# A two-layer decode and prefill step: the first column pair of the first projection in plain matmul units, and intermediate rows stored in memory by chunk and partition

## The edit

The first pair is computed as eight plain units (four blocks of 272 rows, two column tiles), each accumulating 24 matmuls over the full depth; four of these units are placed between transposes. ScalarE copies their results out. The sums of activation blocks are formed for the second pair, in blocks of 272 rows rather than by row tile, and the second pair has an order of products of its own. The fourth activation sum is made on GpSimd after the first pair. The input tiles have three buffers in place of four. The rotary passes of the first pair come after the second pair's combinations. In memory, the projected rows lie by head, chunk and partition (q and k 1 KB per partition and chunk, v and gate together 4 KB), the sample rows in tensors of their own; the gated rows of both layers lie by chunk and partition. Each store of the projection is now two transfers per tile, the prompt part in pieces of 128 elements; retention loads a chunk with three transfers in place of four.

```diff
-def phase_heads(nc, sb, ps, sem, A, out):
+def phase_heads(nc, sb, ps, sem, A, qk_out, vg_out):
...
-    XB, TP = 4, 3
+    XB, TP = 3, 3
     ORDER = (0, 1, 2, 3, 4, 5, 6)
-    ORDER_0 = (0, 2, 5, 1, 4, 3, 6)
+    ORDER_1 = (0, 2, 5, 3, 1, 4, 6)
     A11, S2, A12, S3, S1, A22, S4 = range(7)
+    A21 = S4
...
-        cos, sin = sb(ctx, "y1cos", [P, T], F32), sb(ctx, "y1sin", [P, T], F32)
-        junk = cos
...
+                        if kind == "rope":
+                            chunks, rows = (x[bass.ds(u, 1), ..., j, :] for x in qk_out)
+                        else:
+                            at = (0 if kind == "copy" else 4) + 2 * s + j
+                            chunks, rows = (x[bass.ds(v - kinds.index(kind) // 2, 1), ..., at, :] for x in vg_out)
+                        sp.dma_start(chunks.rearrange("o c p t -> p (o c) t"),
+                                     C[s][:, j, 0:SEQ].rearrange("p (c t) -> p c t", t=P)).then_inc(stored[s], 16)
+                        sp.dma_start(rows.rearrange("o p t -> p (o t)"), C[s][:, j, SEQ:T]).then_inc(stored[s], 16)
 
                 def pair(v, s, kind, prev, first, last):
...
+                        pe.wait_ge(*((xa, t - TP + 1) if t - TP < NH else (s2_raw, t - TP - NH + 1)))
                     pe.wait_ge(normed, t + 1)
                     for k in range(KD):
...
+                def unit(b, j):
+
+                    n, h, i = 2 * b + j, b // 2, b % 2
+                    pe.wait_ge(w_low, j + 1)
+                    pe.wait_ge(x22 if h else xa, NH if i else HB // P + 1)
+                    if n >= 2:
+                        pe.wait_ge(taken, n - 1)
+                    for kk in range(KD):
+                        half, k = kk // KH, kk % KH
+                        idx = (A21, A22)[half] if h else (A11, A12)[half]
+                        for p, (w, x) in enumerate(((first_hi, xh), (first_hi, xl), (first_lo, xh))):
+                            last = nc.tensor.matmul(bank[:, n % 2, 0:HB], w[:, 2 * j + half, k, :],
+                                                    x[:, idx, k, i * HB:(i + 1) * HB],
+                                                    start=(kk == 0 and p == 0), stop=(kk == KD - 1 and p == 2))
+                    last.then_inc(units, 1)
+
                 def first_pair():
-                    operand = {A11: xa, A12: xa, A22: x22, S1: xs1, S2: xs2, S3: xs3, S4: xs4}
-
-                    def product(idx, i):
-                        weights(0, idx)
-                        pe.wait_ge(operand[idx], NH if i else HB // P + 1)
-                        if idx == A12:
-                            pe.wait_ge(x22, 3)
-                        if idx == A22:
-                            pe.wait_ge(x22, 4)
+                    dma_wait(pe, ident_in, 1)
+                    for t in range(4):
+                        turn(t)
+                    unit(0, 0)
+                    turn(4)
+                    unit(0, 1)
+                    turn(5)
+                    turn(6)
+                    unit(1, 0)
+                    turn(7)
+                    unit(1, 1)
+                    turn(8)
+                    turn(9)
+                    for b in range(2, 4):
+                        for j in range(2):
+                            unit(b, j)
+                    pe.wait_ge(units, 8)
+                    pe.sem_inc(mm, 7)
+
+                def second_pair():
+                    operand = {S1: xs1, S2: xs2, S3: xs3, S4: xs4}
+                    for idx in ORDER_1:
+                        weights(1, idx)
+                        if idx == A11:
+                            pe.wait_ge(taken, 8)
+                            pe.wait_ge(s2_raw, NT - NH)
                         if idx == S2:
-                            pe.wait_ge(x22, 5)
+                            pe.wait_ge(s1_done, 2)
                         if idx == S1:
-                            pe.wait_ge(s1_done, 1)
-                        if idx == S3:
-                            pe.wait_ge(c11, 1)
+                            pe.wait_ge(c11, 2)
                         if idx == S4:
-                            pe.wait_ge(u2_done, 1)
-                        part(0, idx, i, SLOT_0[idx])
-
...
-                def split_next(u, s):
-                    high(u, s, SPLIT)
+                def high_first():
+                    for j in range(2):
+                        act.wait_ge(raw_in, 32)
+                        nc.scalar.activation(first_hi[:, 2 * j:2 * j + 2, :, :],
...
+                    first, second = (A11, A12) if TILES[t][0] == 0 else (A21, A22)
+                    nc.scalar.activation(xh[:, first, :, offs(t)], by_k(t)[:, 0, :, :], ACT.Copy)
+                    nc.scalar.activation(xh[:, second, :, offs(t)], by_k(t)[:, 1, :, :], ACT.Copy).then_inc(x_hi, 1)
                     if TILES[t][0] == 0:
-                        nc.scalar.activation(rawA[:, :, :, offs(t)], by_k(t), ACT.Copy).then_inc(x_raw, 1)
-                        nc.scalar.activation(xh[:, A11:A12 + 1:A12 - A11, :, offs(t)], by_k(t), ACT.Copy).then_inc(x_hi, 1)
-                    else:
-                        nc.scalar.activation(xh[:, A22, :, offs(t)], by_k(t)[:, 1, :, :], ACT.Copy).then_inc(x_hi, 1)
-
-                def high_sums(t):
-                    n = t - NH + 1
-                    for idx, there in ((S3, s3_raw), (S2, s2_raw), (S1, s1_raw)):
-                        act.wait_ge(there, n)
-                        nc.scalar.activation(xh[:, idx, :, offs(t)], xr[:, idx, :, offs(t)], ACT.Copy).then_inc(s_hi, 1)
-                    act.wait_ge(s4_raw, n)
-                    nc.scalar.activation(xh[:, S4, :, offs(t)], xr[:, S4, :, offs(t)], ACT.Copy).then_inc(s4_hi, 1)
+                        nc.scalar.activation(rawA[:, 0, :, offs(t)], by_k(t)[:, 0, :, :], ACT.Copy).then_inc(x_raw, 1)
+
+                def take_unit(n):
+                    b, j = n // 2, n % 2
+                    act.wait_ge(units, n + 1)
+                    nc.scalar.activation(C[0][:, j, b * HB:(b + 1) * HB], bank[:, n % 2, 0:HB], ACT.Copy).then_inc(taken, 1)
+
+                def high_sum(idx, i):
+                    v = (slice(None), idx, slice(None), slice(i * HB, (i + 1) * HB))
+                    nc.scalar.activation(xh[v], xr[v], ACT.Copy).then_inc(s4_hi if idx == S4 else s_hi, 1)
 
                 def save_first(u):
                     act.wait_ge(mm, 7 * u + 1)
...
-                for t in range(NT + 2):
+                for t in range(NT + 1):
                     if t < NT:
                         roots(t)
-                    if 1 <= t <= NT:
+                    if t >= 1:
                         take(t - 1)
-                    if t == XB:
-                        split_next(0, 0)
-                    if t == NH + 4:
-                        save_first(0)
-                    if t >= NH + 2:
-                        high_sums(t - 2)
+                    if t == 2:
+                        high_first()
+                    if t in (6, 7, 8, 9):
+                        take_unit(t - 6)
+                high(1, 1, SPLIT[0:3])
+                take_unit(4)
+                high(1, 1, SPLIT[3:7])
+                act.wait_ge(s3_raw, NT - NH)
+                for i in range(2):
+                    high_sum(S3, i)
+                take_unit(5)
+                act.wait_ge(s2_raw, NT - NH)
+                for i in range(2):
+                    high_sum(S2, i)
+                take_unit(6)
+                for i in range(2):
+                    act.wait_ge(s1_raw, i + 1)
+                    high_sum(S1, i)
+                take_unit(7)
                 over_pairs(act, pair)
                 tanh(PAIRS - 1, 1, 3, 1, 0, c12)
...
             def _(pool):
-                pool.wait_ge(x_raw, NH)
-                for t in range(NH, NT):
-                    n = t - NH + 1
-                    pool.wait_ge(s2_raw, n)
-                    nc.gpsimd.tensor_tensor(xr[:, S4, :, offs(t)], rawA[:, 1, :, offs(t - NH)], xr[:, S2, :, offs(t)],
-                                            ALU.subtract).then_inc(s4_raw, 1)
-                    pool.wait_ge(s4_hi, n)
-                    nc.gpsimd.tensor_tensor(xl[:, S4, :, offs(t)], xr[:, S4, :, offs(t)], xh[:, S4, :, offs(t)],
-                                            ALU.subtract).then_inc(xs4, 1)
+                pool.wait_ge(s2_raw, NT - NH)
+                pool.wait_ge(mm, 7)
+                for i in range(2):
+                    at = slice(i * HB, (i + 1) * HB)
+                    nc.gpsimd.tensor_tensor(xr[:, S4, :, at], rawA[:, 1, :, at], xr[:, S2, :, at], ALU.subtract).then_inc(s4_raw, 1)
+                for i in range(2):
+                    at = slice(i * HB, (i + 1) * HB)
+                    pool.wait_ge(s4_hi, i + 1)
+                    nc.gpsimd.tensor_tensor(xl[:, S4, :, at], xr[:, S4, :, at], xh[:, S4, :, at], ALU.subtract).then_inc(xs4, 1)
 
             @block.vector
...
+                def low_first():
```

(198 more changed lines are left out.)

33 lines of the change are left out of this document (13 added, 20 removed).

## What the kernel has to compute

```python
def retention_layer(h, s0, pos, w_in, head_norm, w_out):      # 4 heads, dk 256, dv 512
    proj = h @ w_in                                            # 1024 -> 6144 columns
    q, k, v, gate = split(proj)                                # 1024, 1024, 2048, 2048 columns
    q = rope(q, pos)
    k = rope(k, pos) * (RET_DK ** -0.5)
    o, s_new = chunked_linear_recurrence(q, k, v, log_a, s0)   # chunks of 128 rows
    o = _rms(o) * head_norm
    return (o * jax.nn.silu(gate)) @ w_out, s_new
...
h = h + retention_layer(rmsnorm(h, ret_norm), ...)
h = h + ssd_layer_full(rmsnorm(h, ssm_norm), ...)              # a Mamba-2 mixer
return rmsnorm(h, final_norm), states
```

## Where the time went without the edit

| | |
|---|---|
| time, median of 3 | 2268.73 us (2264.75 to 2270.7) |
| the profiled execution | 2267.79 us, its span 2266.0 us |
| mean granted clock of TensorE | 0.964 |
| TensorE matmul busy | 2089.3 us (92%), 14126 instructions |
| VectorE busy | 1270.8 us (56%) |
| ScalarE busy | 856.6 us (38%) |
| GpSimd busy | 384.2 us (17%) |
| DMA | 423239 packets, 273.95 MB, 121 GB/s |

### Its profile

How to read it: one execution, slowest core, us unless ns; L and a number is a source line. 1 busy time by engine, 2 the same in 40 slices (tenths; PEclk the granted TensorE clock), 3 DMA queues, 4 the chain that set the end, 5 groups by cost and what they waited for, 6 DMA issues and landing times. The chain is left out here.

```text
span 2266.0 us, 42099 instructions
## 1 busy us (share of the span) xinstructions
PE 2089.3 (92%) x14126; PEld 1897.3 (84%) x14126; DVE 1270.8 (56%) x1912; ACT 856.6 (38%) x1905; POOL 384.2 (17%) x572
## 2 busy tenths in 40 slices
PE   3999999999699997999698999999999999957998
PEld 3999999999467665888498999999999999855886
DVE  7899655666234346323144767685757676663331
ACT  6212212322222234323144545454545445463331
POOL 1000000000122211000001434242433334320000
PEclk8899999999899998999899999999999999988999
DMA  4133233231788798344332333333333332365340
GB/s 146 62 110 111 101 114 96 97 105 68 214 243 253 238 275 293 103 113 131 87 103 61 78 86 90 80 85 79 96 85 82 84 99 76 77 194 155 109 126 28
DMA packets 423239, 273.95 MB, mean 121 GB/s; under 512 B 116433, under 2 KB 389041, under 8 KB 423017
## 3 DMA queue, kind: packets, MB, share of 16 engines
q1 hardware_dynamic: 374902, 242.77, 37.2%
q10 hardware_dynamic: 48144, 28.76, 4.2%
HBM read 184.59 MB, written 86.88 MB: 120 GB/s over the span
## 5 line engine op out<-in xcount | busy, mean ns | idle before, releaser
L1438 PE MATMUL p3acc_ps<-xn2hi,p3whi 128*128 128x272 f32 x1536 | 462.9, 301 | 20.5 <-DVE xn2lo L2152 14.3
L1438 PE MATMUL p3acc_ps<-xn2lo,p3whi 128*128 128x272 f32 x1536 | 447.1, 291 | 0.0
L1438 PE MATMUL p3acc_ps<-xn2hi,p3wlo 128*128 128x272 f32 x1536 | 447.0, 291 | 0.0
L246 PE MATMUL p1ps<-x1hi,w1hi 128*128 128x272 f32 x1344 | 391.3, 291 | 4.2 <-DVE y1out L527 4.2
L246 PE MATMUL p1ps<-x1hi,w1lo 128*128 128x272 f32 x1344 | 390.5, 291 | 0.0
L246 PE MATMUL p1ps<-x1lo,w1hi 128*128 128x272 f32 x1344 | 389.5, 290 | 0.0
L1438 PEld LDWEIGHTS p3acc_ps<-xn2hi,p3whi 128*128 128x128 f32 x1536 | 293.8, 191 | 21.8 <-DVE xn2lo L2152 14.4
L1438 PEld LDWEIGHTS p3acc_ps<-xn2lo,p3whi 128*128 128x128 f32 x1536 | 294.1, 191 | 0.2
L1438 PEld LDWEIGHTS p3acc_ps<-xn2hi,p3wlo 128*128 128x128 f32 x1536 | 293.5, 191 | 0.0
L246 PEld LDWEIGHTS p1ps<-x1hi,w1hi 128*128 128x128 f32 x1344 | 255.8, 190 | 4.4 <-issue 4.4
L246 PEld LDWEIGHTS p1ps<-x1hi,w1lo 128*128 128x128 f32 x1344 | 255.9, 190 | 0.0
(11 more groups left out here) (287 smaller groups left out, 4053.6 us busy)
## 6 DMA issues: line engine op xcount, KB each, us to landing
ret_proj<-y1out SPq DMA_DIRECT2D x48, 544.0 KB, 2.7
w1raw<-in_ret_w_in SPq DMA_DIRECT2D x48, 512.0 KB, 5.0
p3raw<-in_ssm_w_in SPq DMA_DIRECT2D x48, 512.0 KB, 4.4
r_vg<-ret_proj SPq DMA_DIRECT2D x64, 256.0 KB, 3.6
r_sin<-in_state_ret SPq DMA_DIRECT2D x32, 512.0 KB, 5.9
out_ret_sample<-r_sout ACTq DMA_DIRECT2D x32, 512.0 KB, 6.0
s_cr<-sums SPq DMA_DIRECT2D x64, 256.0 KB, 3.3
r_qk<-ret_proj SPq DMA_DIRECT2D x64, 128.0 KB, 2.4
```

The source lines that it names most:

```text
L246: last = nc.tensor.matmul(bank[:, 2 * at + i, 0:HB], w[s][:, idx, k, :], x[:, idx, k, i * HB:(i + 1) * HB], start=(k == 0 and j == 0), sto ...
L1438: last = nc.tensor.matmul(pr_ps[:, n % 2, 0:TB], wt[:, j % 2, k, :], x[:, k, b * TB:(b + 1) * TB], start=(k == 0 and i == 0), stop=(k == K ...
```

## A guess before measuring

VectorE and ScalarE were taken to bound the first 60 us, TensorE the projection after that and nearly retention. 2268.7 - 18 (plain pair, after VectorE's part) - 4 (layout) = 2247 us, range 2231 to 2262.

## Timing with the edit

The edit hardly moved the run time (-0.23%).

| | before | after |
|---|---|---|
| time, median | 2266.32 us (2263.39 to 2270.71, 16 runs) | 2261.25 us (2258.99 to 2266.07, 16 runs) |
| the profiled execution's span | 2266.0 us | 2263.6 us |
| last matmuls of the projection begin | 569.0 us | 562.1 us |
| DMA packets | 423239 | 388682 |

The ratio is 0.9977 (95% interval 0.9971 to 0.9984): 5 us faster, where 22 us were forecast. In the two traces the projection ends 6.9 us earlier and the kernel 2.4 us earlier. The difference between these two figures belongs to single executions: from the last matmuls of the projection to the end of the kernel the eight traces of this study show 1696 to 1704 us, with no order by kernel.

What follows compares the result with a forecast made beforehand.

Steps and rivals of the forecast that it cites:

- The plain pair costs 3 us of TensorE and fills the gaps between transposes: Start of the first projection: plain first pair takes 192 TensorE matmuls for 168, 3 us more; units run between transposes.
- The second pair begins near 54 us and ends near 76 us, 28 us earlier on TensorE: First projection: transposes done near 46 us, last units near 54, second pair's 168 products near 76 instead of 104.
- VectorE takes part back, so that 18 of the 28 us are kept: First projection: the first pair's rotary passes follow the second pair in one lump on VectorE; 18 us of gain kept.
- The layout gives 4 us at the starts of the stages: Starts of retention and of the output projections: reads in rows of 1 to 4 KB gain 4 us.
- Small-piece stores could stretch each pair by 2 us: Projection, strongest way to slower: stores delay weight loads in the same queue, 24 pairs by 2 us, 2295 us; slower 0.04.

## Review

### Why the prediction was wrong

**The direction was right, the size was not: 5 us came of a forecast of 22.** The main cause is VectorE's list of work up to the end of the second pair of the first projection. The change lets TensorE run ahead there, but leaves VectorE as much to do (82.3 us busy in the first 100 us, 80.0 before) and puts three rotary passes in one lump (84.2 to 97.0 us) in front of the combination of the second pair that frees the buffer for TensorE's next product; the kernel before had one pass there. A combination is a sum that VectorE forms of finished products. The end of that lump in the changed kernel, and TensorE's next product:

```profile
95.73 0.72 DVE L610 TENSOR_TENSOR y1out<-y1prod,y1out 128x544 f32<-128x544 f32 x1
96.37 0.72 DVE L611 TENSOR_TENSOR y1out<-y1prod,y1out 128x544 f32<-128x544 f32 x1
97.01 0.72 DVE L592 TENSOR_TENSOR y1out<-p1ps,y1sums 128x544 f32<-128x544 f32 x1
...
97.87 0.56 PE L257 MATMUL p1ps<-x1hi,w1hi 128*128 128x272 f32 x1 [10.34 <-DVE y1out L592]
```

VectorE takes the combination (L592) right behind the last pass with no gap, and TensorE, which has stood since 87.5 us, starts 0.1 us after it has ended. With the first pair's two passes left out (8.6 us of VectorE) the kernel was 8 to 10 us faster than the changed one and the wait fell to 3.1 us. (This also let a weight load be issued 13 us sooner, for which VectorE had stood only 0.3 us.) With the combination put ahead of the passes it was about 6 us faster, and TensorE stopped 8.5 us for a later combination instead, 1.3 us of which VectorE waited for weights.

**The plain pair costs 3 us of TensorE and fills the gaps between transposes.** Right. TensorE issued 280 matmuls in the first 60 us where it had issued 123, and its wait for normalized tiles fell from 36.7 to 17.5 us.

**The second pair begins near 54 us and ends near 76 us, 28 us earlier on TensorE.** It ended at 84.2 us where it had ended at 104.1 us before: 20 us earlier, so this step was too good by 8 us on its own.

- It began 5 us late, at 58.9 us. The last transposes were issued at 44.0 us, sooner than the 46 us assumed, but four of the eight plain units stand behind them: 96 matmuls, which are 12 us at 0.126 us each, where the estimate left 8 us. They took 13.6 us, in part at a lowered clock (0.67 from 44 to 48 us).
- It stopped 2.6 us at 77.3 us for a combination that VectorE had late, and issued only 22 matmuls from 80 to 84 us at a granted clock of 0.63, where 32 would fit at 0.126 us each.

Part of VectorE's delay came from GpSimd. It now makes its fourth sum in blocks of 1088 elements, and VectorE's low parts beside it took 3.3 to 3.6 us instead of 1.2. With GpSimd's part left out the 2.6 us wait was gone; the kernel was 3 us faster, which is not clear of the noise. The Trainium skill, "SBUF — State Buffer", section "Who interferes with whom", says that a VectorE instruction with two SBUF inputs contends with a GpSimd instruction that reads SBUF, and that the one that is issued second is blocked until the other is done. The trace agrees: VectorE's subtraction of 61.78 us ended at 65.33, 1.1 us after GpSimd's pair of 5.54 us had ended at 64.19, that is, about its own 1.2 us behind it:

```profile
58.65 5.54 POOL L473 TENSOR_TENSOR x1raw<-x1first,x1raw 128x1088 f32<-128x1088 f32 x2 [58.19 <-PEq L310]
...
61.78 3.55 DVE L548 TENSOR_TENSOR x1lo<-x1raw,x1hi 128x1088 fp32r<-128x1088 f32 x1 [2.48 <-issue]
```

**VectorE takes part back, so that 18 of the 28 us are kept.** This is the step that failed: 7 us were kept. The lump was seen, and its cost was put in as 10 us, to be taken from whatever TensorE had won. But VectorE's rows from 61.8 to 97.7 us have no gap above 0.3 us, so the end of its list sets when TensorE goes on, and a TensorE that comes earlier mostly waits longer. With GpSimd's sum left out TensorE came to the wait 4 us earlier and went on only 2.4 us earlier, just as much as the lump ended earlier. The lump had a second price too, in these stretches:

```profile
80.00:84.00 4.00, 4.00 (x22) 4.00 (x23) 4.00 (x7) 0.00 (x0) 0.00 (x0) 0.63 0.00 0
...
92.00:96.00 4.00, 0.00 (x0) 0.00 (x0) 3.86 (x7) 0.00 (x0) 0.00 (x0) 0.50 0.55 156
96.00:100.00 4.00, 2.13 (x9) 2.16 (x10) 3.81 (x6) 0.00 (x0) 0.00 (x0) 0.50 0.95 265
100.00:104.00 4.00, 4.00 (x22) 4.00 (x21) 3.63 (x6) 1.49 (x3) 0.00 (x0) 0.57 0.69 189
104.00:108.00 4.00, 4.00 (x34) 4.00 (x34) 3.71 (x7) 2.27 (x5) 0.00 (x0) 1.00 0.74 213
```

(length, busy us and instructions of TensorE, its weight loads, VectorE, ScalarE and GpSimd, granted clock, DMA share, GB/s; five stretches of the changed kernel, the first of them behind the 2.6 us wait.) While TensorE stood, the granted clock fell to 0.50, the 1.2 GHz level, and the 31 matmuls from 97.9 to 104 us took 6 us where 4 us at 0.126 us each would do. So of the 20 us by which the second pair ended earlier, the wait took 10.3 and the clock 2; the 7 to 8 that remain are the 6.9 us by which the projection ended earlier. The lump's 10 us, measured as 12, were thus nearly right in size; what was wrong is that they were taken from 28 us as if a fixed price: had TensorE ended the second pair at 76 us, VectorE's combination at 97.0 us would have been the one it waited for all the same, unless VectorE's list had ended earlier too (argued from the run without GpSimd's sum, not run). With GpSimd's sum and the two passes both left out the kernel was 17 us faster than before, most of the forecast. The check that would have shown it was at hand in the trace before: VectorE was busy 34 of the 40 us from 60 to 100 with TensorE waiting for it just 4.2 us, so there was hardly a gap there for work to move into.

**The layout gives 4 us at the starts of the stages.** Wrong: with the layout alone the kernel took 0.9997 of the time before (0.9988 to 1.0006). There were fewer packets (388682 for 423239), but the waits stayed. In the last projection the gated rows land no sooner (7.0 us for 6.8), and its first wait is 12.9 us for 12.3. At the start of retention the first wait is 14.3 us for 15.5. TensorE stands there from 562.6 us on, but the first load of v and gate is issued at 573.1 us; only the last 3.8 of the 14.3 us are that transfer:

```profile
573.07 0.43 SPq L815 DMA_DIRECT2D r_vg<-ret_vg  x1
...
576.89 1.09 PE L895 MATMUL r_vps<-r_ident,r_vg 128*128 128x128 f32 x4 [14.26 <-DMA r_vg<-ret_vg]
```

**Small-piece stores could stretch each pair by 2 us.** They did not: with the layout alone TensorE issued 3340 matmuls from 100 to 520 us, as before.

### What to carry to other kernels

When a change feeds the bounding engine sooner at the start, add up what the next engine must do until the point where the two meet again: the gain is limited by how much earlier that list ends, not by how early the first engine starts. Deferred work does not vanish into an engine that is busy 34 of 40 us; look at what stands behind it in the same queue, and put the result that releases a buffer ahead of the passes that release nothing. A layout with larger rows gave nothing here; at the start of retention the wait is made mostly of what comes before the transfer is issued, so look at the issue time before crediting a shorter transfer.

### What the runs showed of the hardware

- A subtraction of VectorE on two SBUF tiles of 128x1088 takes 1.2 us alone and up to 3.6 us beside a GpSimd operation on tiles of the same size; GpSimd's own took 2.8 to 3.2 us each. In the kernel before GpSimd's pieces were 128x512 (1.3 us), and the VectorE subtraction that ran beside one (at 48.81 us) took 1.74 us where others of its size took 0.68.
- Stores cut from one row of 4352 bytes per partition into eight of 512 bytes and one of 256 raised the DMA share by 0.05 in a stage at 0.31; with them the kernel took as long as before.
- Once TensorE had stood 10.3 us it ran its next matmuls at a granted clock of 0.50, 0.23 us apart, until about 103.4 us. After the 2.6 us wait the granted clock from 80 to 84 us was 0.63 in the changed kernel (22 matmuls) and 1.00 with the combination put ahead of the passes (34 matmuls), though the wait was the same.
